# The end of a dense block reordered by token tile, and the next layer's first projections made tile by tile

## The diff under test

The last dense chunk finishes tile 0 (turn, down) before the turn and down products of tile 1, and tile 0's turn and the preceding step's down products are ahead of tile 1's up products. For layer 1, tile 0 is turned and the values of tile 0 and the halves of both index queries are made from it ahead of the turn of tile 1; the index keys' half of tile 0 comes behind that turn, then the halves of tile 1, the values of tile 1, and the keys over both tiles. The order of the jobs and their PSUM banks follow.

```diff
-        proj1 = [("qi", 0), ("qi", 1), ("ki",), ("v", 0), ("v", 1), ("k",)] + [("q", m) for m in range(8)]
+        proj1 = [("v", 0), ("qi", 0), ("qi", 1), ("ki",), ("v", 1), ("k",)] + [("q", m) for m in range(8)]
+        P1_BANK = (4, 5, 0, 1, 6, 7) + tuple(range(8))
...
-            bank, job = ps[j if j < N_FIRST else j - N_FIRST], proj1[j]
+            bank, job = ps[P1_BANK[j]], proj1[j]
...
-            for q in range(2 * NC + 2):
-                if q < 2 * NC:
-                    ffn_up(q)
-                if 1 <= q <= 2 * NC:
+            for q in range(2 * NC - 1):
+                ffn_up(q)
+                if q >= 1:
                     ffn_turn(q - 1)
                 if q >= 2:
                     ffn_down(q - 2)
-
-
-            for tt in range(TT):
-                pe.wait_ge(lnx[1]["x"], tt + 1)
-                transposes(2, x, tt)
-            for tt in range(TT):
-                transposed(2, tt)
+            ffn_turn(2 * NC - 2)
+            ffn_down(2 * NC - 3)
+            ffn_up(2 * NC - 1)
+            ffn_down(2 * NC - 2)
+            ffn_turn(2 * NC - 1)
+            ffn_down(2 * NC - 1)
...
+            def by_tile(j, tt):
+                tok = slice(tt * P, (tt + 1) * P)
+                return over_k(ps[P1_BANK[j]][:, tok], w1_cols(proj1[j]), lambda k: xT[:, k, tok])
+
+            pe.wait_ge(lnx[1]["x"], 1)
+            transposes(2, x, 0)
+            transposed(2, 0)
             pe.wait_ge(ld_win1, 64)
+            v_rows(ps[P1_BANK[0]], 0).then_inc(pr_pe, 1)
+            by_tile(1, 0)
+            by_tile(2, 0)
+            pe.wait_ge(lnx[1]["x"], 2)
+            transposes(2, x, 1)
+            by_tile(3, 0)
+            transposed(2, 1)
+            for j in (1, 2, 3):
+                by_tile(j, 1).then_inc(pr_pe, 1)
...
-            for j, job in enumerate(proj1):
+            v_rows(ps[P1_BANK[4]], 1).then_inc(pr_pe, 1)
+            for j in range(5, NP1):
                 if j == N_FIRST:
                     index_scores()
-                bank = ps[j if j < N_FIRST else j - N_FIRST]
                 if j >= N_FIRST:
 
                     pe.wait_ge(idx_relu, j - N_FIRST + 1)
...
+                over_k(ps[P1_BANK[j]][:, 0:S], w1_cols(proj1[j]), lambda k: xT[:, k, :]).then_inc(pr_pe, 1)
```

More of the change, by code:

```diff
@@ L1928, in _, with w1_cols, v_rows @@
                     ffn_down(q - 2)
-            for tt in range(TT):
-                pe.wait_ge(lnx[1]["x"], tt + 1)
-                transposes(2, x, tt)
-            for tt in range(TT):
-                transposed(2, tt)
-            pe.wait_ge(ld_win1, 64)
+            ffn_turn(2 * NC - 2)
[4 more added lines that the diff above has]
+            ffn_down(2 * NC - 1)
+            def w1_cols(job):
+                c = {"q": 0, "k": K1, "qi": QI1, "ki": KI1}[job[0]] + (P * job[1] if len(job) > 1 else 0)
+                return lambda k: w_in1[:, k, c:c + P]
+            def v_rows(bank, tt):
+                return over_k(bank[:, 0:DH + 8], lambda k: xT[:, k, tt * P:(tt + 1) * P],
+                              lambda k: w_in1[:, k, V1:V1 + DH + 8])
+            def by_tile(j, tt):
[4 more added lines that the diff above has]
+            transposed(2, 0)
+            pe.wait_ge(ld_win1, 64)
+            v_rows(ps[P1_BANK[0]], 0).then_inc(pr_pe, 1)
[7 more added lines that the diff above has]
+                by_tile(j, 1).then_inc(pr_pe, 1)
             def index_scores():
```

## The program it belongs to

```python
def even_layer(x, ...):           # layer 0
    ...
    x = layer_norm(ALPHA * x + mix @ w_out, ln1_g, ln1_b)
    return layer_norm(ALPHA * x + swiglu(x, ffn_gate, ffn_up, ffn_down), ln2_g, ln2_b)

def odd_layer(x, ...):            # layer 1
    q, k, v, qi, ki, wi = _split_cols(x @ w_in, W_IN1_SIZES)
    mix = dsa_attention(q, k, v, qi, ki, wi, rel_bias)   # index scores, top-k keys, softmax
    x = layer_norm(ALPHA * x + mix @ w_out, ln1_g, ln1_b)
    return layer_norm(ALPHA * x + moe_swiglu(x, router, exp_gate, exp_up, exp_down), ln2_g, ln2_b)

def swiglu(x, w_gate, w_up, w_down):
    return (jax.nn.silu(x @ w_gate) * (x @ w_up)) @ w_down
```

## Where the time went without the edit

| | us |
|---|---|
| median of three runs | 1298.79 |
| lowest, highest | 1297.54, 1300.82 |
| the profiled execution, its own time | 1299.05 |
| span of its profile | 1297.2 |
| TensorE busy in the span | 1159.1 (89%) |
| VectorE busy | 953.1 (73%) |
| ScalarE busy | 745.6 (57%) |

### Profiler output for the unedited kernel

The page is one execution under the profiler, slowest core; times in us unless marked ns, Lnnn a source line. Parts: engine busy times, 40 slices in busy tenths (PEclk is TensorE's granted clock), DMA queues, the critical chain, the costliest instruction groups (busy, mean ns, idle before and its releaser), DMA issues.

```text
span 1297.2 us, 15819 instructions
## 1 busy us (share of the span) xinstructions
PE 1159.1 (89%) x5608; PEld 929.0 (72%) x5608; DVE 953.1 (73%) x1129; ACT 745.6 (57%) x853; POOL 55.5 (4%) x72
## 2 busy tenths in 40 slices
PE   6977799999979896899999999999899899889883
PEld 5954578888768745788788788788677677677762
DVE  4466364445336536888988888988999999999995
ACT  3356243443302514676676677677678787788781
POOL 0038000000001300000000000000000000000000
PEclk9978899999979895999999999999999999999997
DMA  9450236655350420697887987977989999899870
GB/s 358 152 227 1 98 130 246 245 237 229 122 227 2 162 99 33 227 402 301 365 367 308 392 339 305 422 305 308 426 334 382 384 381 382 346 426 388 336 331 35
DMA packets 43950, 348.95 MB, mean 269 GB/s; under 512 B 5264, under 2 KB 11760, under 8 KB 18416
## 3 DMA queue, kind: packets, MB, share of 16 engines
q1 hardware_dynamic: 38592, 334.93, 63.7%
q10 hardware_dynamic: 5296, 13.24, 2.9%
HBM read 347.08 MB, written 1.07 MB: 268 GB/s over the span
## 4 chain that ended last, share of the span: by engine, by line
PE 62%; DVE 17%; issue 8%; ACT 6%; DMA 4%; POOL 1%; DVEq 0%; ACTq 0%; SPq 0%
PE ps L1628 14%; PE ps L1630 14%; PE ps L1629 14%; DVE gu_lo L1031 8%; PE ps L1609 6%; DVE dn_lo L1031 2%; PE ps L1863 2%; ACT moe_dn_hi L656 2%; PE ps L1864 2%; DMA W<-in_l_w_out 2%; ACT moe_up_hi L656 2%; DVE W L1517 1%; PE ps L2050 1%; DMA dn<-in_l_exp_down 1%; ACT W L694 1%
## 5 line engine op out<-in xcount | busy, mean ns | idle before, releaser
L1031 DVE TENSOR_TENSOR gu_lo<-gu,moe_up_hi 128x2048 fp32r<-128x2048 f32 x176 | 402.3, 2286 | 36.8 <-ACT moe_up_hi L656 36.3
L656 ACT CAST moe_up_hi<-gu 128x2048 fp32r<-128x2048 f32 x176 | 336.5, 1913 | 0.1
L1031 DVE TENSOR_TENSOR dn_lo<-dn,moe_dn_hi 128x2048 fp32r<-128x2048 f32 x88 | 201.2, 2286 | 12.2 <-ACT moe_dn_hi L656 12.0
L1863 PE MATMUL ps<-moe_up_hi,xg_hi 128*128 128x512 f32 x352 | 147.0, 418 | 39.9 <-DVE gu_lo L1031 36.0
L656 ACT CAST moe_dn_hi<-dn 128x2048 fp32r<-128x2048 f32 x88 | 168.8, 1919 | 10.1 <-PE ps L1630 7.0
L1628 PE MATMUL ps<-moe_up_hi,xg_hi 128*128 128x512 f32 x352 | 140.1, 398 | 9.9 <-DVE gu_lo L1031 7.6
L1864 PE MATMUL ps<-gu_lo,xg_hi 128*128 128x512 f32 x352 | 140.4, 399 | 0.0
L1630 PE MATMUL ps<-moe_up_hi,xg_lo 128*128 128x512 f32 x352 | 138.0, 392 | 0.0
L1629 PE MATMUL ps<-gu_lo,xg_hi 128*128 128x512 f32 x352 | 137.9, 392 | 0.0
L656 ACT CAST hT_hi<-ps 128x256 fp32r<-128x256 f32 x66 | 24.6, 373 | 189.1 <-PE ps L2017 98.4
L1863 PEld LDWEIGHTS ps<-moe_up_hi,xg_hi 128*128 128x128 f32 x352 | 67.6, 192 | 75.1 <-DVE gu_lo L1031 57.4
(11 more groups left out here) (272 smaller groups left out, 2024.8 us busy)
## 6 DMA issues: line engine op xcount, KB each, us to landing
gu<-in_l_exp_gate_up SPq DMA_DIRECT2D x88, 2048.0 KB, 12.8
dn<-in_l_exp_down SPq DMA_DIRECT2D x88, 1024.0 KB, 12.4
gu<-in_l_ffn_gate_up SPq DMA_DIRECT2D x11, 2048.0 KB, 9.4
dn<-in_l_ffn_down SPq DMA_DIRECT2D x11, 1024.0 KB, 4.8
W<-in_l_w_out ACTq DMA_DIRECT2D x2, 4096.0 KB, 17.8
W<-in_l_w_in SPq DMA_DIRECT2D x4, 1608.0 KB, 12.9
W<-in_l_w_cols SPq DMA_DIRECT2D x5, 1024.0 KB, 12.3
gu<-in_l_cmpk_w SPq DMA_DIRECT2D x1, 2048.0 KB, 17.8
```

The lines of the kernel that those rows point to most:

```text
L656: return nc.scalar.copy(dst, src)
L1031: return v.tensor_tensor(dst, src, hi.bitcast(F32), ALU.subtract)
L1863: mm(dst, x_both(k), high[h][:, k % 4 * HALF:(k % 4 + 1) * HALF], start=(k == 0), stop=False)
```

## Forecast, written ahead of the run

Bound by TensorE's 1.30 us stall, then VectorE normalising both tiles: projections start 6.4 us earlier but last 21.9 instead of 20.29 us, saving 4.8 us. Predicted 1293.9 us, between 1290.5 and 1296.8.

## Measured

Run time went down by 0.56%.

The changed kernel took 1292.50 us in the median (1291.08 to 1293.13, five runs); the kernel before 1300.36 us (1297.54 to 1301.33, five runs). The ratio is 0.9944, with a 95% interval from 0.9933 to 0.9956: between 5.7 and 8.7 us of 1300 were saved. The profiled executions span 1297.2 and 1291.3 us. They are 5.9 us apart, so the profiles can account for 5.9 of the 7.9 us between the medians; the rest is how these two executions lie among the runs of their kernels.

A forecast was written before the change was run, and what follows sets the result against it.

The forecast's parts named there:

- TensorE's stall at the end of the dense block: Before tile 0's last dense products: 1.30 us stall removed, products end some 1.7 us earlier, only 0.7 us left.
- The start of the projections: Layer 1: tile 0 turned from about 360.8 us, copied by 363.4 us, so projections start 6.4 us earlier.
- The price of splitting: Layer 1 projections: 128-column product costs 115 ns like one of 72; a split job 3.7 us instead of 3.5.
- The length of the jobs: Six layer 1 projection jobs: 19.1 + 2.8 = 21.9 us with the same warm-up, ending near 385.3 us.
- Waiting for tile 1: Layer 1 projections: tile 1's rows, ready at 366.4 us, are never waited for.
- The rest of the kernel: Behind the jobs: index scores and query projections follow on the path, so the 4.8 us saved should carry to the end.
- The way to slower: Layer 1 jobs: short products all run at 1.2 GHz, ending about 8 us later, at 1307 us; slower 0.05.
- up to 2.8 us more: Layer 1 jobs: if the shorter gap keeps the clock up, up to 2.8 us more is saved; no chance given.
- The strongest rival: Layer 1 stretch, from a follow-up experiment: most of the gain is clock, shown by 5 us or more; no chance given.

The follow-up runs named there:

- tile by tile alone: Changed kernel with the dense block's old order restored, projections still split by tile; ratio to the kernel before 0.9954 (0.9942 to 0.9967), 6.0 us.

## Review

### Why the prediction was right, and which term was mis-sized

The main cause of the measured 7.9 us between the medians (1300.36 and 1292.50 us) is that TensorE makes projections of tile 0 while VectorE normalises tile 1, in time in which it was idle. With those products moved behind the turn of tile 1, and all else of the change kept, the kernel took as long as before (ratio 1.0000, 0.9991 to 1.0009), and the first six projection jobs ended 5.5 us later than in the changed kernel: 50.51 against 44.97 us from a common instruction, the turn of dense step 19, the third from the last. Some 0.7 of these 5.5 us are an estimate of shorter time at half clock on this path (3.4 us lost instead of 4.1, from the granted clocks and the length of tile 1's turn); the rest is the filled time. In the profiles the whole change saved 5.67 us of this stretch.

- **TensorE's stall at the end of the dense block.** The prediction had 1.30 us of stall removed and tile 0's dense products ending 1.7 us earlier, of which VectorE's order would leave 0.7 us. Counted from the common instruction, those products ended 1.82 us earlier (14.26 against 16.08 us) and tile 0's addition began 0.92 us earlier (15.27 against 16.19 us), as soon as the low half of the last turned activation was made. Right in kind, 0.2 us small. The stall was not removed altogether: 0.92 us of it came back behind the last turn, and TensorE's last dense product ended only 0.34 us earlier (18.46 against 18.80 us), off the path. The prediction's reading that TensorE had only a turn to do while VectorE normalised leaves out tile 1's last down products, which ran until 358.30 us; its sum doesn't use this.
- **The start of the projections.** The step "tile 0 is turned from about 360.8 us and copied by 363.4 us, so projections start 6.4 us earlier" is the term that was mis-sized. It took the first turn at the 1.94 us that it needed before, at half clock. The clock fell at 362.8 us instead of 361.6 us and the turn took 1.09 us, 0.85 us less; with the 0.2 us of the item above the jobs started 7.48 us earlier. They took 0.2 us longer than predicted, so the stretch gained 5.67 us and not 4.8.
- **The price of splitting.** A matrix instruction of 128 columns was put at 115 ns, as one of 72 columns costs, because the load of its stationary operand sets the pace. Measured: 7.31 us over 64, 114 ns. From first start to next start it is 112 ns at 128 columns (372.42 to 379.57 us, 64 of them) and 109 ns at 72 (379.57 to 381.31 us, 16 of them), at full clock. The Trainium skill, TensorE: Matmul & The Clock Gate, section "Back-to-back issue gap", says that in a stream of loads and products the spacing is set by both; the trace agrees in that the spacing hardly changed as the columns fell from 128 to 72, while each load kept its 128 columns. No run changed the load alone. The three split jobs cost some 0.2 us together, where the prediction added 0.6: without half clock and turn the six jobs come to about 17.9 us, and unsplit they took 17.64 us when the clock never fell.
- **The length of the jobs.** Predicted 21.9 us: 19.1 us at full clock, the turn of tile 1 included, and 2.8 us lost to half clock "with the same warm-up". Measured 22.1 us (362.89 to 384.99 us): 18.7 and 3.4 us (half of 6.8 us). The two misses nearly cancel, and that is luck: the warm-up was not the same, as full clock came back 6.8 us after the start and not 5.5. In the kernel before the rows give 375.2 us and 5.4 us for it, where the prediction read 375.4 and 5.5.
- **Waiting for tile 1.** Its rows were ready at 366.7 us and its turn began at 371.55 us: never waited for, as predicted.
- **The rest of the kernel.** The saving was to be carried to the end, and was: on the two time axes, which differ by 0.5 us at the common instruction, the distance is 5.15 us at the end of the jobs, 5.40 us at the first cast of the gated activation in the expert loop, 5.50 us at the last one 387 us later, and 5.9 us at the end. The last 0.4 us arose behind these casts, and no run isolates it.
- **The way to slower.** The short products were to keep the clock at 1.2 GHz for the whole of the jobs. They didn't: full clock came back 6.8 us after the first of them. At 1.2 GHz they do cost twice as much, 218 ns a matrix instruction against 109 (72 columns, 362.89 to 366.37 us and 379.57 to 381.31 us, 16 each). By the prediction's own terms (start at 363.4 us, twice 19.1 us) this way ends 11.5 us later than before, at 1310 us, and not 8 us later. The "up to 2.8 us more" of a clock that stays up did not come either: the clock fell, only later.

The strongest rival was that the gain is one of clock. It is a real price: with idle time filled by products that nobody reads, and nothing made early, the clock never fell in this stretch and the kernel was 0.2% faster (0.9979, 0.9971 to 0.9988; 3.57 us in this stretch). But that is less than the 5.67 us of the change, and the split kernel without early products kept no gain. In the change's own trace the turn of tile 1 gained 0.9 us by running at full instead of half clock (1.04 against 1.97 us), and the jobs lost 0.7 us more to half clock than before (3.4 against 2.7 us): 0.2 us of the 5.67 is clock.

The two halves of the change are not equal. In the profiles the new chunk order alone saved 1.9 us of the stretch, tile by tile alone 5.1 us, and both 5.67 us, so there they don't add. By time the chunk order alone gives 0.9984 (0.9974 to 0.9993) or 2.1 us, tile by tile alone 0.9954 (0.9942 to 0.9967) or 6.0 us, and both 5.7 to 8.7 us, which doesn't decide it. The prediction counted 0.7 us for the chunk order; its earlier start is worth 0.92 us, and its other 0.9 us, when alone, came with a shorter time at half clock (10.2 instead of 13.7 us). What shortened it stays open.

The time fell inside the range, 1.4 us below its centre, and part of this nearness is luck. The forecast saved 4.9 us, from a kernel before of 1298.79 us (the median of three runs); five runs of that kernel gave 1300.36 us, and the saving was 7.9 us, with 5.7 to 8.7 us by the ratio. So the saving was put 3 us small. The two profiles, from the common instruction, give 6.4 us: 5.67 us in this stretch, 0.9 us more than the sum, and 0.8 us behind it, which the sum did not have. The remaining 1.5 us lie between the profiled executions and the medians, and no trace shows them.

### What to carry to other kernels

Where one engine normalises tile after tile and the next one waits for all tiles, start the next one's products on the first tile, and check two prices in the rows: what a product costs once it is short, and at which clock the early work will run. Idle time ahead of a dense stretch was paid twice here, once as idle time and once as half clock after it (3.6 us in the kernel before). Two parts that shorten the same gap need not add: in the profiles 1.9 and 5.1 us alone made 5.67 us together. Before counting on an earlier end on one engine, read the order of the next engine's stream: here 0.9 of 1.8 us came through, because a small step for the other tile stood ahead of the addition.

### What the runs showed of the hardware that was not expected

The same work did not bring the clock back after the same time. From the start of the six unsplit jobs it took 5.4 us in the kernel before and 3.5 us in both profiles with the chunk order alone. With the split jobs it took 6.8 us in the changed kernel, 5.2 us with tile by tile alone and 6.3 us with the jobs split but late. The whole time at half clock was, in the same order, 13.7, 10.2 and 10.2, 6.8, 6.8 and 13.6 us. The Trainium skill, TensorE: Matmul & The Clock Gate, section "What's actually happening", says that the number of products run at the slow clock varies between runs of the same kernel. In this stretch the two profiles of one kernel agree with each other (3.5 us both); over the whole execution 23 timed runs of the kernel before had mean granted clocks from 0.952 to 0.959, so there one kernel does vary. What the profiles show beyond it is a difference between kernels whose work in this stretch hardly differs. For a forecast added up from rows it means a term of one to two microseconds that can't be read from the rows of before.
